# Five reorderings in a two-model transformer kernel: modulation sums on TensorE, latents pipelined, roots first, vectors and weight loads asked for earlier

## The chip, the cores and the metric

The kernel runs on 1 core of one Trainium2 chip. The metric is the device time of one execution in microseconds (us). Of the kernel before, three runs are shown: 5057.23, 5058.7 and 5047.1 us, with a median of 5057.23 us. One execution was taken by the profiler, and its rows are quoted below.

The engines are named as the profile names them: PE is the matrix engine (TensorE) and PEld its weight loads, DVE is VectorE, ACT is ScalarE, POOL is GpSimd, SP is SyncE, which here only issues transfers. A "q" behind a name (ACTq, SPq) marks the issue of a transfer by that engine.

## The reference

A batch of one sequence of 256 tokens of width 1024 passes through two models, one after the other, all in float32.

```
first_block (2 layers), for tokens x and a context ctx of 256 tokens:
  m   = silu(c) @ w_mod + b_mod              # 6 vectors of 1024: shift, scale, gate, shift, scale, gate
  h   = rmsnorm(x) * g * (1 + scale) + shift
  z   = h @ w_in                             # cq 256, ckv 128, kr 32, fourier 256, pool 256, gates 3072
  q   = rmsnorm(cq) @ w_uq ; k, v = rmsnorm(ckv) @ w_ukv, rope on 32 columns
  att = softmax(q k^T) v over context and tokens, 8 heads
  x  += gate * ((g_a*(att@w_oa) + g_b*(fourier(z)@w_ob) + g_c*(pool(z)@w_oc)) @ w_out)
  x  += gate * peer(rmsnorm(x) * g2 * (1 + scale) + shift)
  # layer 0 does the same for ctx; layer 1 only needs keys and values of ctx
x = rmsnorm(x) * final_g
second_block (1 layer): the same frame, with m = silu(c_2) @ ada_w_2 + ada_b_2, z = h @ w_in_2 (3328
  columns), dilated attention and a bidirectional RWKV-7 recurrence in the place of the mix, then peer
peer(h): top 16 of 128 keys twice per head, top 16 of their sums, so 8 * 16 = 128 experts a token;
  y = sum_e softmax * gelu(down[e] . h) * up[e]      # each expert is a row of 1024 float32
```

## The kernel before, in words

The kernel is written by hand, engine by engine. A class `Walk` holds the order of the work as Python generators; `Vector`, `Tensor`, `Scalar`, `Pool` and `Sync` inherit it and write the instructions of one engine each. Every `yield` ends a unit. Each engine runs its own instructions strictly in the order in which they were written, and engines meet only in semaphores. Data lives in one SBUF tensor, `arena`, and PSUM is used as 8 banks of 512 columns (`ps`).

`weave(front, back, rate)` interleaves two stages, on every engine alike: after each unit of `front` it adds `rate` to a debt and takes a unit of `back` for each whole one. What is left of `back` comes after `front` has ended.

The stages in order of time, with the span's times of the profiled execution:

- Up to 136 us: constants, first norms, modulation vectors of layer 0, first columns of z.
- `start1`, to about 354 us: `qkv` for the four tiles of 128 tokens (tokens 0 and 1 and context 2 and 3), then `attend`. It is woven with `modvec`, which computes the remaining modulation vectors of layer 0 on PE: 8 matmuls with two columns of stationary data and 512 moving columns for each vector of 512.
- Branches, gates, `project`, `modulate` and the first queries of the experts, to about 560 us. `project` adds gate * (mixed @ w_out) to x. `modulate` normalises x, applies scale and shift, and transposes the result.
- The first gather, to 2395 us: for each of 4 tiles, 128 rows of `down` and 128 rows of `up` are fetched for each of 128 tokens by POOL's indirect transfers (512 KB each); DVE takes the dot products, PE and DVE add the weighted rows. Woven behind it is the rest of layer 0 for the context and much of layer 1 for x.
- `x_second`, 2398 to 2669 us: layer 1 of the context tiles' keys and values (`modulate`, `tok_major`, `qkv` for tiles 2 and 3), `attend` with 16 heads' steps, `gate_first`, `project`. It is woven with `modsum` at a rate of 0.5, which computes the 12 modulation vectors of the second model.
- `modulate` for layer 1's experts, and the second gather, 2 tiles, to 3549 us. Woven behind it are the queries and then the first norm and z blocks of the second model for tile 0.
- Second model: `second_norm(1)`, `second_rows`, 7 times `z_block(1, j)`, attention and recurrence, to 4177 us; `project(2)`, `modulate(2)`, queries, and the third gather, to 5045 us.

What the change and the prediction's steps touch:

- `modsum` (Vector L795, Tensor L1492, Scalar L2207, Pool L2615). For each vector, POOL loads two halves of 1 MB each of `ada_w_2` into `wbuf[2]`, and DVE multiplies and adds four pieces of 128x512 of each half into an accumulator (8 instructions a vector). PE then sums over the partitions with one matmul against a column of ones (`K.small[:, 57:58]`), DVE adds the bias in `finish`, and ACT stores the vector to memory (`mod_scratch`). POOL's loads of a half wait for the half two before it to be read, and its load of the bias waits for `finish` of the vector before; the next loads are behind it on POOL.
- `qkv` (Vector L896, Tensor L1576, Scalar L2262). For one tile: normalise and scale the latent parts on ACT and DVE, transpose them on PE, copy them with a gain on ACT; multiply by `w_uq` and copy; rotate on DVE; transpose on PE; the same for the keys and values. All of a tile comes before the first of the next.
- `modulate` (Vector L853, Scalar L2239). ACT first asks for three rows of 1024, broadcast to 128 partitions (gain, scale, shift; `take_row`, `take_mod`), then squares and takes the root for the first tile. DVE waits for gain and scale, combines them, and then for each of the two tiles waits for ACT's sum of squares, scales, waits for the root, takes the reciprocal, and does two passes over 1024 columns. ACT squares the second tile after it has copied the first tile's transposes.
- `project` (Scalar L2362) asks for the gate row. There are four row buffers, used in turn; a row's load waits until the row four before it is done with.
- `second_rows` (Sync L2771) issues five small loads for the recurrence. On SP it stands ahead of the seven loads of `z_block(1, j)` (2 MB each), and it waits for the end of `second_norm(1)` on DVE:

```python
    def second_rows(self):
        K, A, S = self.K, self.K.A, self.S
        self.wait_ge(*K.marks["second_normed"])
        for d in range(2):
            self.e.dma_start(K.LW[0:64, d, :], A["w_decay_up_2"][0, d]).then_inc(S.rows_in, 16)
```

- `Sync.fetch` (L2669): a load into a slot waits until PE is done with what was in that slot, and for slot 2, which shares its memory with the gather's buffers, also until DVE has done its last dot product. The seven loads of `z_block(1, j)` use the three slots in turn, from slot 0.

The profile's line L1458 is the helper for every matmul, L1464 for every transpose, L720, L707, L713 and L715 for DVE's scalar_tensor_tensor, tensor_tensor and tensor_scalar, L2136 for every ACT operation.

## Time and profile before

| | before |
|---|---|
| median of the runs shown | 5057.23 us |
| runs | 5057.23, 5058.7, 5047.1 us |
| time of the profiled execution | 5047.09 us |
| its span, first to last instruction | 5045.3 us |
| PE busy | 3675.8 us, 73% |
| DVE busy | 2651.3 us, 53% |
| POOL busy | 1987.9 us, 39% |
| ACT busy | 811.5 us, 16% |
| mean granted PE clock | 0.823 of full |
| moved from memory | 1324.58 MB, 263 GB/s over the span |

The busy time of an engine is the time in which it executed, registers, waits and the issue of transfers left out. The profiled execution is 10.1 us below the median of the runs. The granted clock is given as a share of full speed: 0.50 is 1.2 GHz and 1.00 is 2.4 GHz, and a value between them is a stretch with some of both. In the page's slices (40 of 126 us each) a digit is tenths.

### The profile page before, as it was taken

How to read it: one execution, taken by the hardware profiler on the slowest of the kernel's cores; microseconds unless marked ns; L12 is line 12 of the kernel's file. 1: busy time of each engine (PE TensorE's matmuls, PEld its weight loads, DVE VectorE, ACT ScalarE, POOL GpSimd, SP SyncE). 2: the span in 40 equal slices, each digit the busy share in tenths (PEclk: the TensorE clock that was granted, in tenths of full speed). 3: DMA queues.
4: the chain of work that ended last, by engine and by line, in shares of the span. 5: the costliest groups of instructions: out<-in, count | busy, mean ns of one | idle time of the engine just before them, and what ended most of it. 6: DMA issues, size and time to landing. Idle time of an engine off the chain costs nothing.

```text
span 5045.3 us, 35079 instructions
## 1 busy us (share of the span) xinstructions
PE 3675.8 (73%) x10678; PEld 1851.5 (37%) x10678; DVE 2651.3 (53%) x5589; ACT 811.5 (16%) x1937; POOL 1987.9 (39%) x2088
## 2 busy tenths in 40 slices
PE   7679487887677888776465876667678985776776
PEld 3247343454342224431243422221356653322111
DVE  1211567455778335566445665566353333666676
ACT  1110112211111012111101111111131111111111
POOL 0000266554566444455102666466000000666665
PEclk9779799999789999876567999765879997899656
DMA  4235599999999999999535999899400004999998
GB/s 164 84 95 138 209 355 326 334 342 347 354 364 344 348 345 314 328 339 336 176 116 208 348 362 379 323 377 360 150 1 1 1 1 143 329 371 341 383 370 328
DMA packets 482032, 1328.13 MB, mean 263 GB/s; under 512 B 40396, under 2 KB 139980, under 8 KB 481336
## 3 DMA queue, kind: packets, MB, share of 16 engines
q0 software_dynamic: 301824, 1099.07, 58.6%
q1 hardware_dynamic: 173872, 204.09, 12.4%
q10 hardware_dynamic: 6152, 22.74, 1.2%
q8 instruction: 88, 1.44, 0.1%
q14 instruction: 96, 0.79, 0.0%
HBM read 1324.58 MB, written 1.17 MB: 263 GB/s over the span
## 4 chain that ended last, share of the span: by engine, by line
PE 33%; DMA 18%; issue 18%; DVE 13%; POOL 11%; SPq 2%; ACT 2%; another core or an unknown queue 1%; DVEq 0%; ACTq 0%; POOLq 0%
PE ps L1458 32%; POOL arena L2663 11%; DMA arena<-in_peer_up,arena 6%; DVE arena L720 4%; DVE arena L707 4%; DMA arena<-in_w_mod 3%; SPq L2675 2%; DMA arena<-in_peer_v,arena 2%; DMA arena<-in_peer_down,arena 2%; ACT arena L2136 2%; DMA arena<-in_w_oc 2%; PE ps L1464 1%; DMA arena<-in_ada_w 1%; DMA arena<-in_peer_u,arena 1%
## 5 line engine op out<-in xcount | busy, mean ns | idle before, releaser
L1458 PE MATMUL ps<-arena 128*128 128x512 f32 (+6 forms) x10100 | 3569.0, 506 | 1097.9 <-DMA arena<-in_peer_up,arena 309.1
L1458 PEld LDWEIGHTS ps<-arena 128*128 128x128 f32 (+3 forms) x10100 | 1762.9, 202 | 2847.5 <-issue 2002.0
L720 DVE SCALAR_TENSOR_TENSOR arena<-arena,ps 128x1024 f32<-128x1024 f32 x1024 | 1241.1, 1217 | 526.8 <-DMA arena<-in_peer_down,arena 271.0
L2663 POOL DMA_INDIRECT arena<-in_peer_down,arena x768 | 735.0, 957 | 1259.0 <-DVE arena L724 674.4
L2663 POOL DMA_INDIRECT arena<-in_peer_up,arena x768 | 741.4, 965 | 580.5 <-PE ps L1458 330.8
L2136 ACT ACTIVATE arena<-arena 128x128 f32<-128x128 f32 (+5 forms) x1250 | 448.0, 385 | 2211.7 <-issue 673.4
L2663 POOL DMA_INDIRECT arena<-in_peer_u,arena x256 | 244.5, 955 | 833.2 <-DVE arena L724 740.1
L720 DVE SCALAR_TENSOR_TENSOR ps<-arena,ps 128x512 f32<-128x512 f32 x508 | 383.1, 754 | 146.9 <-DMA arena<-in_peer_up,arena 90.0
L707 DVE TENSOR_TENSOR arena<-ps,arena 128x512 f32<-128x512 f32 (+3 forms) x198 | 135.5, 684 | 583.5 <-PE ps L1458 552.2
L2136 ACT ACTIVATE arena<-ps 128x512 f32<-128x512 f32 (+3 forms) x345 | 175.2, 508 | 1190.9 <-PE ps L1458 743.2
L1464 PE MATMUL ps<-arena 128*128 128x128 f32 (+2 forms) x578 | 126.7, 365 | 265.6 <-DVE arena L707 183.0
L2663 POOL DMA_INDIRECT arena<-in_peer_v,arena x256 | 242.1, 946 | 170.3 <-PE ps L1458 83.2
L707 DVE TENSOR_TENSOR arena<-arena 128x512 f32<-128x512 f32 (+9 forms) x412 | 252.1, 612 | 63.9 <-ACT arena L2136 42.8
L707 DVE TENSOR_TENSOR arena<-arena,ps 128x256 f32<-128x256 f32 (+2 forms) x136 | 74.4, 547 | 387.0 <-PE ps L1458 330.8
L1464 PEld LDWEIGHTS ps<-arena 128*128 128x128 f32 (+2 forms) x578 | 92.0, 182 | 339.4 <-issue 178.2
L2136 ACT ACTIVATE arena<-ps,arena 128x256 f32<-128x256 f32 (+2 forms) x140 | 71.2, 509 | 720.3 <-PE ps L1458 342.0
L720 DVE SCALAR_TENSOR_TENSOR arena<-arena 128x512 f32<-128x512 f32 (+6 forms) x151 | 110.0, 729 | 62.5 <-DMA arena<-mod_scratch 55.7
L2136 ACT ACT_TABLE_LOAD x88 | 112.9, 1283 | 98.1 <-DVE arena L715 42.2
L724 DVE COPY arena<-ps 128x512 f32<-128x512 f32 (+5 forms) x69 | 39.7, 575 | 161.8 <-PE ps L1458 148.0
L1066 DVE MAX8 arena<-ps 128x8 f32<-128x128 f32 x128 | 28.6, 286 | 121.3 <-PE ps L1458 106.5
L728 DVE TENSOR_REDUCE arena<-ps 128x1 f32<-128x512 f32 (+2 forms) x50 | 30.3, 606 | 109.4 <-PE ps L1458 89.1
L720 DVE DVE_READ_ACCUMULATOR arena<-arena,ps 128x1 f32 x1024 | 84.4, 82 | 0.0
(33 smaller groups left out, 507.9 us busy)
## 6 DMA issues: line engine op xcount, KB each, us to landing
arena<-in_w_mod SPq DMA_DIRECT2D x24, 2048.0 KB, 8.5
arena<-in_w_in SPq DMA_DIRECT2D x72, 512.0 KB, 5.5
arena<-in_w_in SPq DMA_DIRECT2D x14, 2048.0 KB, 12.9
arena<-in_w_pq SPq DMA_DIRECT2D x12, 2048.0 KB
arena<-in_ada_w POOLq DMA_DIRECT2D x24, 1024.0 KB, 7.5
arena<-in_w_out SPq DMA_DIRECT2D x8, 2048.0 KB, 11.5
arena<-mod_scratch ACTq DMA_DIRECT2D x26, 512.0 KB, 6.5
arena<-in_peer_down,arena POOLq DMA_INDIRECT x768
```

The lines of the kernel that those rows point to most:

```text
L707: self.e.tensor_tensor(o, a, b, op).then_inc(*(inc or self.inc(self.S.vec)))
L720: self.e.scalar_tensor_tensor(o, a, s, b, op0, op1, accum_out=accum).then_inc(*(inc or self.inc(self.S.vec)))
L724: self.e.tensor_copy(o, a).then_inc(*(inc or self.inc(self.S.vec)))
L728: self.e.tensor_reduce(o, a, AX, op).then_inc(*(inc or self.inc(self.S.vec)))
L1066: e.max(v[j][:, 0:8], src[j]).then_inc(*self.inc(S.vec))
L1458: return self.e.matmul(o, l, r, start=start, stop=stop)
L1464: ins = self.e.transpose(o, x, self.K.ident)
L2136: self.e.activation(o, i, f, bias=bias, scale=scale, accum_out=accum).then_inc(*(inc or self.inc(self.S.act)))
L2663: self.e.indirect_dma_start(out=o, out_offset=None, in_=table, in_offset=bass.IndirectOffsetOnAxis(ap=idx.bitcast(U32), axis=0)).then_inc( ...
L2675: self.e.dma_start(f(s.ap), src).then_inc(self.S.w[s.i], 16)
```

## The change

1. `modsum` becomes `modhalf`. The partial sums on DVE are gone: PE multiplies each of the 8 pieces of a vector's weights (128x512) by one column of silu(c_2), into one bank, two matmuls at the first and two at the second unit of each half. The half is marked as read by PE (`half_read`), not by DVE. DVE keeps the bias and ACT the store. The weave's rate goes from 0.5 to 0.55, with 50 units of `modhalf` in all.
2. `qkv` is cut into `latents`, `products` and `turns`, and a new `qkvs` orders them over the tiles: the next tile's latents stand between a tile's products and its turns, and the products of queries and keys stand together. The latents' root uses one column of `small` for queries and another for keys.
3. `modulate` takes both tiles' squares and roots first, then both tiles' passes.
4. `project`, for layer 1 and for the second model, asks for `modulate`'s three rows right behind the gate row (`take_vectors`), and `modulate` then asks for none.
5. `second_rows` moves on SP from ahead of the seven loads of `z_block(1, j)` to behind the third of them.

```diff
-        self.weave(x_second(), self.modsum(K.H2R, vectors), 0.5, rings=("most", "few"), slots=("two", "third"))
+        self.weave(x_second(), self.modhalf(K.H2R, vectors), 0.55, rings=("most", "few"), slots=("two", "third"))
...
+    def qkvs(self, l, m, jobs):
+        yield from self.latents(l, m, *jobs[0])
+        for n, job in enumerate(jobs):
+            yield from self.products(l, m, *job)
+            if n + 1 < len(jobs):
+                yield from self.latents(l, m, *jobs[n + 1])
+            yield from self.turns(l, m, *job)
...
         self.run(self.second_norm(1))
-        self.second_rows()
         for n, j in enumerate(blocks):
             self.run(self.z_block(1, j))
+            if n == 2:
+                self.second_rows()
...
@@ Vector.modsum -> modhalf @@
-            for k in range(4):
-                col = K.svb[:, 4 * half + k, c:c + 1]
-                if half == 0 and k == 0:
-                    self.ts(acc[n % 2], w[:, k, :], col, None, M, None)
-                else:
-                    self.stt(acc[n % 2], w[:, k, :], col, acc[n % 2], M, AD, inc=self.inc(S.acc_made) if half and k == 3 else None)
...
@@ Vector.modulate @@
+        for t in (2 * who, 2 * who + 1):
+            self.norm_scale(K.small[:, t:t + 1], D)
         for n, t in enumerate((2 * who, 2 * who + 1)):
-            self.norm_scale(K.small[:, t:t + 1], D)
             self.stt(K.H2[:, t, :], self.X(t), K.small[:, t:t + 1], gr, M, M)
...
@@ Tensor.modsum -> modhalf @@
+        for n, (l, j) in enumerate(vectors):
+            c = 0 if l < 2 else 2
             b = self.bank()
             self.wait_ge(*self.vacant(b))
-            self.wait_ge(*self.next(S.acc_made))
-            self.mm(b.ap[0:1, :], K.small[:, 57:58], K.arena[:, at + 1024 + 512 * (n % 2):at + 1536 + 512 * (n % 2)], True, True).then_inc(*self.fill(b))
+            for half in range(2):
+                self.halves_in += 1
+                w = K.wbuf[2][:, 2048 * half:2048 * half + 2048].rearrange("p (k n) -> p k n", n=512)
+                self.wait_ge(S.sums_in[half], 16 * ((self.halves_in + 1) // 2))
+                for k in range(4):
+                    i = self.mm(b.ap[0:1, :], K.svb[:, 4 * half + k, c:c + 1], w[:, k, :], half == 0 and k == 0, half == 1 and k == 3)
+                    if k == 1:
+                        yield
+                i.then_inc(*(self.fill(b) if half else self.inc(S.half_read)))
+                self.mark(("sums", self.halves_in))
+                yield
...
@@ Scalar @@
+    ahead = None
+
+    def take_vectors(self, l, g, i0, who):
         self.take_row(g)
         self.take_mod(l, who, i0 + 1)
         self.take_mod(l, who, i0)
-        for n, t in enumerate((2 * who, 2 * who + 1)):
+
+    def modulate(self, l, g, i0, who, HT):
+        K, S = self.K, self.S
+        if (l, i0) != self.ahead:
+            self.take_vectors(l, g, i0, who)
+        for t in (2 * who, 2 * who + 1):
             self.norm_scale(self.X(t), K.small[:, t:t + 1], K.H2[:, t, :])
+        for n in range(2):
...
     def project(self, l, who, MX, ty):
         self.take_mod(l, who, 2)
+        if l:
+            self.take_vectors(l, self.K.A["norm2_g"][l] if l < 2 else self.K.A["norm2_g_2"][0], 3, who)
+            self.ahead = l, 3
```

`latents`, `products` and `turns` hold the instructions that `qkv` held, cut at its yields; on ACT the copies of the transposes are in `turns`.

## Rows read from the trace of the kernel before

**Rows 1.** The page, 40 slices of 126 us: tenths of the transfer engines' time.
```profile
DMA  4235599999999999999535999899400004999998
```
**Rows 2.** Windows: stretch, length, busy us of each engine, PE clock, transfer share, GB/s.
```profile
2425.00:2452.00 27.00, 17.11 (x61) 10.40 (x62) 13.06 (x28) 5.04 (x15) 2.33 (x4) 0.75 0.34 117
2452.00:2622.00 170.00, 88.06 (x284) 56.93 (x284) 85.19 (x135) 19.13 (x42) 19.40 (x29) 0.58 0.38 136
```
**Rows 3.** Groups of instructions, 2452 to 2622: busy us, mean ns | idle before them.
```profile
L720 DVE SCALAR_TENSOR_TENSOR arena<-arena 128x512 f32<-128x512 f32 x70 | 52.7, 752 | 3.2
...
L713 DVE TENSOR_SCALAR arena<-arena 128x512 f32<-128x512 f32 x10 | 4.9, 488 | 53.6 <-DMA arena<-in_ada_w 53.6
```
**Rows 4.** Waits, 2452 to 2622: who waited for whom, us in total, times, longest.
```profile
POOL arena L2631 <- DVE arena L707: 144.2, 10, 18.2
```
**Rows 5.** Chain of waits: start, us, what; the first and last of nine loads.
```profile
2471.23 5.60 DMA arena<-in_ada_w
...
2601.20 5.62 DMA arena<-in_ada_w
```
**Rows 6.** A window in the attention of `start1`, which runs alone there.
```profile
300.00:345.00 45.00, 35.44 (x124) 28.45 (x125) 10.42 (x22) 8.65 (x21) 0.00 (x0) 0.52 0.33 79
```
**Rows 7.** Chain: a modulation vector of `start1`, then two heads' matmuls, two heads apart.
```profile
217.25 7.05 PE ps L1458 x16
...
314.97 3.79 PE ps L1458 x12
...
326.77 3.79 PE ps L1458 x12
```
**Rows 8.** Timeline of PE at full clock: matmuls of 256 and of 128 columns.
```profile
4239.34 16.46 PE L1458 MATMUL ps<-arena 128*128 128x256 f32 x64 [0.97 <-issue]
...
4256.27 14.97 PE L1458 MATMUL ps<-arena 128*128 128x128 f32 x72 [0.47 <-ACT arena L2136]
```
**Rows 9.** Chain, `qkv` of `start1`: the squares that begin tiles 0, 1 and 2.
```profile
136.50 0.52 ACT arena L2136 x2
...
158.27 0.52 ACT arena L2136 x2
...
188.21 0.41 ACT arena L2136 x2
```
**Rows 10.** Timeline, layer 1's `modulate`: start, us, engine, what, count, [idle before].
```profile
2669.59 0.36 ACTq L2156 DMA_DIRECT2D arena<-in_norm_g  x1
...
2672.19 1.28 ACT L2136 ACT_TABLE_LOAD   x1
...
2676.57 0.20 ACT L2136 ACTIVATE arena<-arena 128x1 f32<-128x1 f32 x1 [3.10 <-DVE arena L715]
...
2678.39 1.23 DVE L707 TENSOR_TENSOR arena<-arena 128x1024 f32<-128x1024 f32 x1
...
2682.48 1.06 ACT L2136 ACTIVATE arena<-arena 128x1024 f32<-128x1024 f32 x1
...
2684.28 1.28 DVE L720 SCALAR_TENSOR_TENSOR arena<-arena 128x1024 f32<-128x1024 f32 x1
```
**Rows 11.** Timeline, the second model's `modulate`: first request, first root.
```profile
4219.19 0.34 ACTq L2156 DMA_DIRECT2D arena<-in_norm_g  x1
...
4226.09 0.20 ACT L2136 ACTIVATE arena<-arena 128x1 f32<-128x1 f32 x1 [4.39 <-DVE arena L715]
```
**Rows 12.** Timeline behind `second_norm(1)`: the last copy of its transposes.
```profile
3563.17 0.60 ACT L2136 ACTIVATE arena<-ps 128x512 f32<-128x512 f32 x1 [0.26 <-PE ps L1464]
```
**Rows 13.** Chain: the first load of `z_block(1, j)`, from issue to landing.
```profile
3564.04 8.30 DMA arena<-in_w_in
```
**Rows 14.** Windows, POOL's fetches alone (x: 512 KB each), PE clock, transfer share, GB/s.
```profile
3250.00:3278.00 28.00, 15.02 (x16) 0.80 1.03 404
3278.00:3300.00 22.00, 13.16 (x14) 0.82 1.03 400
...
3450.00:3500.00 50.00, 34.49 (x37) 0.50 0.99 378
```

187 lines of the change are left out of this document (81 added, 106 removed).

## The prediction

> **What bounds the kernel now.** I read the page's slices first. The transfer engines stand at 9 tenths in 24 of 40 slices [rows 1]: those are the three gathers, about 2.9 ms. There a saved wait on PE, DVE or ACT is given back unless it shortens the gather itself. The low slices are the stages between the gathers, and the change works mostly there. So the question in each of them is which wait ends last.
>
> In `x_second` I read the windows, the groups and the waits. The window of its attention lasts 170 us; PE is busy for 88 us of it, at a clock of 0.58, DVE for 85 us [rows 2]. No engine is full. On DVE, `modsum` costs 52.7 + 4.9 us, and ahead of its first piece DVE stands still for 53.6 us waiting for `ada_w` [rows 3]: DVE runs in order, so the attention's maxima and copies stand behind that load. POOL waits 144.2 us for DVE's bias add before it may load on [rows 4]. It is one loop: bias add, issue, 5.6 us of load, a DVE half, the rest, bias add. Nine loads on the chain, the first at 2471.23 and the last at 2601.20, are eight turns of 16.2 us each [rows 5]. The attention goes at the pace of that loop.
>
> **Part 1, `modhalf`.** Removed: 96 DVE instructions of 0.75 us, and DVE's wait for the loads. Added: 96 matmuls with one stationary and 512 moving columns. With two stationary columns eight of them take 7.05 us at full clock (16 records, since each float32 matmul leaves two) [rows 7], so 1.76 us for the two of a unit. At half clock it is twice that.
>
> The new loop on POOL: a half of vector n may be loaded when PE has read the same half of n-1 and DVE has finished n-2. From there to the unit that needs it are three units of `modhalf`. At 0.55 units a step that is 5.5 steps of the attention. The load needs 5.6 us [rows 5] and about 1.3 us of issue. So it is hidden if a step lasts more than 1.3 us, and PE bounds.
>
> PE's share per head: alone, a head takes 5.9 us (two heads from 314.97 to 326.77) [rows 7], and PE is busy 35.4 of 45 us at clock 0.52 [rows 6], so 4.65 us a head. At full clock this is between 2.3 us (all of it halves) and 3.5 us, if the 12 small matmuls and transposes cost 14.97 / 72 = 0.208 us and the four records of 256 columns 16.46 / 64 = 0.257 us each [rows 8]. I take 3.1 us. A head is five steps, 2.75 units of `modhalf`, 4.85 us. Together 7.95 us, and 0.3 us for hand-overs that nothing covers: 8.2 us. PE's own waits for maximum, exponential and copy lie between those units, so they are covered. `modhalf` has done 6 of its 50 units in the 12 steps before the attention; the other 44 need 80 steps, 16 heads. 16 x 8.2 = 131 us, less 3 us for two last units without matmuls, and 3.5 us at each of the two tile ends: 135 us for the 170 us of now. **Minus 35 us.** Bounds: at best PE's lower figure with nothing uncovered, 16 x 7.15 = 114 us and the ends, 121 us (minus 49). At worst the two streams do not overlap: 16 x (5.9 + 4.85) = 172 us (plus 2).
>
> The clock is the premise. In this window PE is busy for 52% at clock 0.58, which is some 30% at full clock [rows 2], and gets mostly half speed. In the new loop it would be busy for over 90%. Between 4239 and 4271 us, with PE busy without a break, matmuls go at full speed [rows 8]. The Trainium skill speaks against it: "TensorE: Matmul & The Clock Gate", section "HAM oscillation — how this bites in real kernels", tells of a kernel with thin tiles in which each group of matmuls waits for its load, so that the clock falls at every wait and each group starts cold. By that rule this edit would put PE behind the `ada_w` loads that now stop DVE, and part of it would run at half speed. The trace has no such loop on PE; it is a rival below, priced from rows.
>
> Ahead of the attention, from 2398 to 2452: 13 us of pieces leave DVE, six units (11 us at full, 21 at half clock) come to PE, in part within its waits. With parts 2 and 3 here, minus 3 us, between minus 9 and plus 6.
>
> **Part 2, `qkvs`.** In `start1` a tile with queries and keys takes 158.27 - 136.50 = 21.8 us, and the next 29.9 us with a modulation vector within it [rows 9]. In the old order each tile's chain of root, transpose and copy for two parts (5 us) has PE idle, and the next tile waits for the copies of the last transposes. In the new order the squares run beside the products, keys' products follow the queries' at once, and the keys' rotation runs beside the queries' transposes. But DVE takes the next latents ahead of the rotation, so their chain moves and does not vanish. I count 3 us for each of the first two tiles and little for the rest: minus 6 us (0 to minus 9). The last vectors of `modvec` follow their own loads and end the stage with the attention; a gain before them moves them too. In the gathers' weaves it is behind transfers: 0, plus or minus 8, since blocks of DVE in that chain can hold up dot products.
>
> **Part 3, roots first.** In layer 1's `modulate` DVE ends the first tile's pass at 2678.39 + 1.23 = 2679.6 and begins the second's at 2684.28 [rows 10]: 4.7 us of waiting, because ACT squares the second tile (1.06 us from 2682.48) only after the copies. In the new order the second square begins when the first root is out; square, read-out, mean, root and reciprocal are then 2.0 us ahead of the first pass. The gap closes: minus 2.7 us at each exposed `modulate`. There are three apart from `x_second`'s: layer 0's at 512 us (the same instructions in the same order), layer 1's, the second model's. If DVE's first pass is what the queries wait for, nothing more is late: all four passes stand ahead of the last transposes either way.
>
> **Part 4, rows with the gate row.** Layer 1: the request is at 2669.59 and the first root at 2676.57 [rows 10]. With the rows there, the root waits for the square (1.25 us) and the table load of 1.28 us, which now hides behind the rows: root at 2672.2. Minus 4.4 us. Second model: request 4219.19, root 4226.09 [rows 11], no table load between; with the rows there, root at 4220.7: minus 5.4 us. There the three rows (1.5 MB) go out beside the first block of `w_out_2`, for which PE waits from the issue; at the 378 GB/s of [rows 14] they could cost 4 us, at fair halves less: plus 1.5 us, 0 to 4. In layer 1 the first half of `w_out` has long landed and `gate_first` covers the rows: 0. Sum of part 4: minus 8.3 us.
>
> **Part 5, weight loads ahead of `second_rows`.** Now the copies end at 3563.8 [rows 12] and the first load, issued at 3564.04, lands at 3572.3 [rows 13]. With three blocks loaded PE begins 8.5 us earlier. But slots 0 and 1 are free once PE has done the last blocks of tile 0, by about 3330, and SP would issue 4.2 MB right then, 200 us before the gather's end, into transfer engines at 0.99 of their time [rows 14]. With such loads in flight POOL fetched 30 rows in 50 us, without them 37 [rows 14]; 7 fetches of 1.35 us for about 4.4 MB of weights, so 9 us for these 4.2 MB. The third block waits for the last dot product, at 3512, and falls in the gather's tail, which is not full: 2 us. Plus 10.3, minus 8.5: **plus 2 us** (minus 6 if the gather has slack, plus 6 if the third block costs its full share). The Trainium skill, "DMA: Bandwidth & Descriptors", section "Where 436 GB/s comes from", puts loads from memory at a limit of about 358 GB/s per core; by it the 4.2 MB would cost 11.7 us. This trace shows 404 GB/s with both kinds in flight, so the limit as stated does not hold here, though the conclusion (moved, not saved) does.
>
> **Sum.** -35 - 3 - 6 - 3 x 2.7 - 8.3 + 2 = -58 us. The profiled execution took 5047.1 us and would take 4989; the median of the runs shown lies 10.1 us above it, and against it I forecast 5057.2 - 58 = **4999 us**.
>
> **The rivals.**
> - A, no overlap: the attention's latencies and the 4.85 us a head add up (172 us in place of 135). For it: PE is in order, so a late half holds up the attention on PE as it did on DVE. Against it: the units stand between a head's scores and its values, where PE idles. 4999 + 37 = 5036 us.
> - B, slower: PE stays at half clock in the weave, as by the skill's rule. A head then costs 4.65 + 9.7 = 14.4 us, 16 of them 230 us and the ends 7, against 170 now: 4999 + 102 = 5101 us. It decides under a clock of about 0.7: there 7.95 us of full-clock work a head become 11.4 us, and the 23 us of the other parts are used up. Against it: at half clock PE would be busy without a break, and [rows 7] show such a burst at full speed. If the clock only swings, half of it cold, it is about 5040 us.
> - C, the loads of part 5 cost no time in the gather: 4999 - 10 = 4989 us. Against it is the share of 0.99.
> - D, the change doesn't hide the rows and the roots: if `project` waits longer for `w_out` by all of the 4 us and the roots' order brings only half, 4999 + 7 = 5006 us.
>
> **How the numbers follow.** Forecast, with C and D within its spread: 0.76, from 4975 to 5022 (the attention 121 to 150 us, the gathers plus or minus 8). A: 0.12. The swinging clock: 0.07. B: 0.05. The range from 4972 to 5034 leaves out B, the swinging clock, part of A and a little below. A measurement of this kernel can tell about 0.3%, 15 us, from no change, so faster means under 5042 us: forecast, A and about half of the swinging clock: 0.91. Within 0.3%: 0.04. Slower: 0.05.
>
> **What would show it.** In the profile of the changed kernel: (1) from `tok_major` to `gate_first` no DVE instruction of 128x512 waits for `ada_w`; PE is busy over 85% at a clock over 0.9, and the attention takes about 135 us. PE waiting for `ada_w` for more than 20 us is A, a clock under 0.7 is B. (2) In both late `modulate` stages the first root comes within 3 us of the fence, the two square sums stand together, and no DVE gap of 4 us remains. (3) The first matmul of `z_block(1, j)` follows the copies within 0.2 us, and the second gather, from its first fetch to its last fold, is about 10 us longer; if it isn't, C. (4) `start1` ends 6 us earlier. The forecast is wrong if the third gather or the first changes by more than 10 us.

## The result and the profile after

The changed kernel takes 4968.11 us (median of 8 runs, 4955.52 to 4979.64) against 5057.37 us for the kernel before on the same chip. The ratio is 0.9825, with a 95% interval from 0.9809 to 0.9842: 89 us less, where 58 us were forecast. The forecast of 4999 us had the right sign and most of the mechanisms, but the time lies just below its range of 4972 to 5034 us.

The profiled execution of the changed kernel took 4983.19 us (span 4981.3), 64 us less than the profiled one of before. The medians differ by 89 us, because this execution lies 15 us above its median and that of before 10 us below. Lines of the kernel have moved in the changed one: the matmul helper is L1444, DVE's `stt` L730, `tt` L717, `ts` L723 and L725, the fence's memset L749.

The page of the changed kernel, the transfer slices that answer to [rows 1], and the clock:

```profile
PEclk9879799998789999876998998856778987999656
DMA  4235699999999999999638999998100005998998
```

The three gathers still fill the transfer engines. Between 2400 and 2770 us the slices are fuller (6, 3 and 8 in place of 5, 3 and 5), because `x_second` ends sooner.

Windows of the attention of `x_second` (columns as in [rows 2], to which it answers), then groups and waits in it (as in [rows 3] and [rows 4]), changed kernel:

```profile
2430.00:2551.00 121.00, 111.74 (x415) 42.01 (x413) 26.74 (x53) 17.41 (x40) 18.98 (x28) 1.00 0.51 170
...
L1444 PE MATMUL ps<-arena 128*1 128x512 f32 (+2 forms) x343 | 102.6, 443 | 6.8 <-DMA arena<-in_ada_w 5.2 <-DVE arena L734 0.8 <-ACT arena L2125 0.7
...
DVE arena L738 <- PE ps L1444: 64.5, 14, 7.8
POOL arena L2625 <- PE ps L1444: 60.4, 16, 7.7
```

PE is busy for 92% of it at the full clock of 1.00 (2.4 GHz), where it was 52% at 0.58. DVE has gone from 85 us to 27 us and waits for PE, as POOL does. No DVE instruction waits for `ada_w`; PE does, for 5.2 us in all.

Timeline of PE there, changed kernel (start us, us, operation, count):

```profile
2436.23 5.64 PE L1444 MATMUL ps<-arena 128*1 128x512 f32 x20 [2.84 <-DMA arena<-in_ada_w]
2441.80 0.66 PE L1450 MATMUL ps<-arena 128*128 128x128 f32 x4
2442.39 7.36 PE L1444 MATMUL ps<-arena 128*1 128x512 f32 x24
2449.68 0.66 PE L1450 MATMUL ps<-arena 128*128 128x128 f32 x4
2450.27 7.44 PE L1444 MATMUL ps<-arena 128*1 128x512 f32 x24
2457.64 0.66 PE L1450 MATMUL ps<-arena 128*128 128x128 f32 x4
2458.23 1.88 PE L1444 MATMUL ps<-arena 128*1 128x512 f32 x4
```

The transposes mark the heads: 7.9 and 8.0 us apart, with nothing uncovered between them. The last line is one unit of `modhalf`, 1.88 us for four records.

Timeline of layer 1's `modulate`, changed kernel (it answers to [rows 10]):

```profile
2598.85 0.06 DVE L749 MEMSET arena<- 1x1 f32 x1
...
2601.48 1.29 ACT L2125 ACTIVATE arena<-arena 128x1 f32<-128x1 f32 x2
...
2603.52 1.28 DVE L730 SCALAR_TENSOR_TENSOR arena<-arena 128x1024 f32<-128x1024 f32 x1
2604.91 1.23 DVE L717 TENSOR_TENSOR arena<-arena 128x1024 f32<-128x1024 f32 x1
2606.17 1.28 DVE L730 SCALAR_TENSOR_TENSOR arena<-arena 128x1024 f32<-128x1024 f32 x1
2607.49 1.23 DVE L717 TENSOR_TENSOR arena<-arena 128x1024 f32<-128x1024 f32 x1
2608.66 0.06 DVE L749 MEMSET arena<- 1x1 f32 x1
```

The four passes of DVE stand together; the gap of 4.7 us before the third is gone. The root comes 2.6 us behind the fence instead of 7.1. From fence to fence it is 9.8 us.

The end of the second gather and the start of `z_block` (windows, then timeline), and the first load of `w_out_2` in the chain, changed kernel:

```profile
2611.00:3484.00 873.00, 593.30 (x1208) 232.70 (x1208) 534.65 (x1135) 127.78 (x324) 490.17 (x512) 0.80 0.93 349
...
3483.91 0.06 DVE L749 MEMSET arena<- 1x1 f32 x1
...
3495.89 4.28 PE L1444 MATMUL ps<-arena 128*128 128x512 f32 x5 [0.78 <-ACT arena L2125]
...
4111.65 13.59 DMA arena<-in_w_out
```

The first matmul begins 0.1 us behind the end of the last copy, for which PE stood still for 0.78 us; in [rows 13] it waited 8.3 us more. The load of `w_out_2` takes 13.59 us beside the rows.

Stages are measured here from fence to fence (a fence is the point between two stages at which DVE and ACT wait for each other), or to the first load behind one. "`start1`, the rest" holds the 60 us ahead of `qkv`, from 76 us on, and the attention. In us:

| stage | before | after | difference | forecast |
|---|---|---|---|---|
| `start1`, `qkv` and vectors | 76.7 | 60.2 | -16.5 | -6 |
| `start1`, the rest | 216.6 | 215.0 | -1.6 | 0 |
| branches and gates | 113.9 | 112.3 | -1.6 | 0 |
| layer 0's `modulate` | 18.9 | 15.9 | -3.0 | -2.7 |
| first gather | 1864.0 | 1865.7 | +1.7 | 0 |
| `x_second` | 242.0 | 192.8 | -49.2 | -38 |
| layer 1's `modulate` | 17.3 | 9.8 | -7.5 | -7.1 |
| second gather to first z matmul | 882.6 | 884.2 | +1.6 | +2 |
| z blocks, attention, recurrence | 604.5 | 615.8 | +11.3 | 0 |
| `project(2)` | 45.2 | 48.8 | +3.6 | +1.5 |
| second model's `modulate` | 17.2 | 8.9 | -8.3 | -8.1 |
| third gather | 806.0 | 811.8 | +5.8 | 0 |

The rows with a forecast sum to minus 79 us; those with a zero take 16 us more in this pair of profiles. Together that is the 64 us between the spans, but for 0.3 us in small pieces. The experiments ask which of these differences are real.

### The profile page after: what moved, and what is told of

Same layout as the page of the kernel before. It is cut to its first block, busy times and chain, and to the rows that moved or that the text cites. A ratio compares the mean times of both kernels' runs of the same rounds, so it can differ in the third digit from the quotient of the medians.

```text
span 4981.3 us, 35297 instructions
## 1 busy us (share of the span) xinstructions
PE 3715.6 (75%) x10846; PEld 1842.7 (37%) x10846; DVE 2583.5 (52%) x5492; ACT 811.1 (16%) x1937; POOL 1987.7 (40%) x2088
## 3 DMA queue, kind: packets, MB, share of 16 engines
q1 hardware_dynamic: 173872, 204.09, 12.4%
## 4 chain that ended last, share of the span: by engine, by line
PE 34%; DMA 18%; issue 18%; POOL 11%; DVE 11%; SPq 3%; ACT 2%; another core or an unknown queue 2%; DVEq 0%; ACTq 0%; POOLq 0%
PE ps L1444 33%; POOL arena L2661 11%; DMA arena<-in_peer_up,arena 6%; DVE arena L717 4%; DVE arena L730 3%; SPq L2673 3%; DMA arena<-in_w_mod 3%; DMA arena<-in_peer_v,arena 2%; DMA arena<-in_peer_down,arena 2%; ACT arena L2125 2%; DMA arena<-in_w_oc 2%; DMA arena<-in_peer_u,arena 2%; PE ps L1450 1%; DMA arena<-mod_scratch 1%
## 5 line engine op out<-in xcount | busy, mean ns | idle before, releaser
L1444 PE MATMUL ps<-arena 128*128 128x512 f32 (+10 forms) x10268 | 3617.0, 504 | 1035.5 <-DMA arena<-in_peer_up,arena 321.1
L1444 PEld LDWEIGHTS ps<-arena 128*128 128x128 f32 (+4 forms) x10268 | 1760.3, 198 | 2836.1 <-issue 2097.1
L730 DVE SCALAR_TENSOR_TENSOR arena<-arena,ps 128x1024 f32<-128x1024 f32 x1024 | 1241.4, 1217 | 537.9 <-DMA arena<-in_peer_down,arena 284.9
L730 DVE SCALAR_TENSOR_TENSOR ps<-arena,ps 128x512 f32<-128x512 f32 x508 | 383.1, 754 | 154.4 <-DMA arena<-in_peer_up,arena 100.8
L717 DVE TENSOR_TENSOR arena<-ps,arena 128x512 f32<-128x512 f32 (+3 forms) x198 | 135.5, 684 | 587.5 <-PE ps L1444 560.1
L717 DVE TENSOR_TENSOR arena<-arena 128x512 f32<-128x512 f32 (+9 forms) x412 | 252.0, 612 | 63.5 <-ACT arena L2125 44.3
L717 DVE TENSOR_TENSOR arena<-arena,ps 128x256 f32<-128x256 f32 (+2 forms) x136 | 74.5, 547 | 395.0 <-PE ps L1444 353.1
L2125 ACT ACTIVATE arena<-ps,arena 128x256 f32<-128x256 f32 (+2 forms) x140 | 71.2, 509 | 678.1 <-PE ps L1444 330.1
L730 DVE DVE_READ_ACCUMULATOR arena<-arena,ps 128x1 f32 x1024 | 84.3, 82 | 0.0
L730 DVE SCALAR_TENSOR_TENSOR arena<-arena 128x1024 f32<-128x1024 f32 (+6 forms) x67 | 46.9, 699 | 48.2 <-DMA arena<-mod_scratch 44.9
```

Of the source, the lines that this page charges most:

```text
L717: self.e.tensor_tensor(o, a, b, op).then_inc(*(inc or self.inc(self.S.vec)))
L730: self.e.scalar_tensor_tensor(o, a, s, b, op0, op1, accum_out=accum).then_inc(*(inc or self.inc(self.S.vec)))
L1444: return self.e.matmul(o, l, r, start=start, stop=stop)
L2125: self.e.activation(o, i, f, bias=bias, scale=scale, accum_out=accum).then_inc(*(inc or self.inc(self.S.act)))
```

## The experiments

All kernels ran against the kernel before on their own chip. What part of the gain an edit holds is read from the ratios (a difference of 0.001 is 5 us); their intervals are 0.0015 to 0.0026 to each side, so a difference of two of them is known to some 12 to 16 us. The stages, where instructions repeat to 0.1 us, say more than the medians.

**The changed kernel again.**

> The changed kernel once more, unaltered. In its first profile the stage from the z blocks to project(2), which no edit touches, took 615.8 us against 604.5 before, at a granted clock of 0.76 against 0.94 in the window where it was lost. Theory 1 (chance of the clock): this execution shows the stage between 603 and 616 us, and not at 615.8 again; the other stage lengths repeat within 2 us (start to gates 275, x_second 193, layer 1's modulate 42, project and modulate of the second model 58 us). Theory 2 (the change itself shifts the stage, by its code or by the later loads of second_rows): 615 to 617 us again. Ratio to the kernel before 0.981 to 0.985.

4965.88 us, ratio 0.9820 (0.9803 to 0.9836). Its attention in `x_second`, a window of the profile:

```profile
2428.00:2558.00 130.00, 119.54 (x431) 44.09 (x429) 27.44 (x53) 20.44 (x45) 19.79 (x30) 0.99 0.53 178
```

The clock is again at full, and the stage takes 131.3 us in place of 128.3. So the result repeats, and 3 us of the attention are chance. The z stage took 608.3 us here, 7.5 us less than in the first profile, with the same code.

**Part 2 undone.** Each tile's latents, products and turns, queries first and keys after, as before:

```diff
-        yield from self.latents(l, m, *jobs[0])
-        for n, job in enumerate(jobs):
-            yield from self.products(l, m, *job)
-            if n + 1 < len(jobs):
-                yield from self.latents(l, m, *jobs[n + 1])
-            yield from self.turns(l, m, *job)
+        for tt, z, QT, KT, VV in jobs:
+            yield from self.latents(l, m, tt, z, QT, KT, VV)
+            if QT is not None:
+                yield from self.products(l, m, tt, z, QT, None, None)
+                yield from self.turns(l, m, tt, z, QT, None, None)
+            if KT is not None:
+                yield from self.products(l, m, tt, z, None, KT, VV)
+                yield from self.turns(l, m, tt, z, None, KT, VV)
```

> The changed kernel with the old order inside qkvs: per tile latents, queries' products, queries' turns, keys' products, keys' turns (all five parts of the change but part 2). Theory 1 (the order alone made start1 shorter): the stage from start1 to the gates goes from 275.2 back to 293 us (+18), x_second from 193 to 195 or 196, the gather stages move by less than 3 us; total +18 to +22 us, near 4988 us. Theory 2 (my forecast of the order was right with 6 us, and the rest of start1's gain came from the clock or the roots): +5 to +9 us, near 4976 us.

4999.99 us, ratio 0.9880 (0.9859 to 0.9902). The fences in the timeline of DVE that begin and end `qkv` in `start1`, first of this kernel, then of the changed one:

```profile
135.87 0.06 DVE L751 MEMSET arena<- 1x1 f32 x1
212.54 0.06 DVE L751 MEMSET arena<- 1x1 f32 x1
```

```profile
135.41 0.06 DVE L749 MEMSET arena<- 1x1 f32 x1
195.60 0.06 DVE L749 MEMSET arena<- 1x1 f32 x1
```

76.7 us against 60.2: the order is worth 16.5 us in `start1` alone. By the ratios part 2 is worth 0.0055, some 28 us, give or take 14. The other weaves show little of the rest: `x_second`'s `qkv` took 19.2 us against 17.4, and the first gather 1867.4 us, within its spread. The 18 us that the stages show lie within the interval.

**Part 2 by halves.** Queries and keys merged, but each tile's latents only when the tile before is done:

```diff
-        yield from self.latents(l, m, *jobs[0])
-        for n, job in enumerate(jobs):
+        for job in jobs:
+            yield from self.latents(l, m, *job)
             yield from self.products(l, m, *job)
-            if n + 1 < len(jobs):
-                yield from self.latents(l, m, *jobs[n + 1])
             yield from self.turns(l, m, *job)
```

> The changed kernel, with queries' and keys' products of a tile together and their turns together, but the next tile's latents only after the tile's turns. Theory 1 (both halves of the new order pay): the merge spares each of the two tiles with queries about 3.6 us (the keys' products run on from the queries', the keys' rotation beside the queries' transposes), 7 us, and the early latents spare about 2.5 us at each of three borders, 8 us with the clock: stage start1 to gates about 283 to 286 us. Theory 2 (only the early latents pay): 293 us. Theory 3 (only the merge pays): 275 us.

4987.16 us, ratio 0.9862 (0.9843 to 0.9881). The fences in its timeline:

```profile
133.95 0.06 DVE L747 MEMSET arena<- 1x1 f32 x1
205.10 0.06 DVE L747 MEMSET arena<- 1x1 f32 x1
```

71.2 us: the merge alone brings 5.5 us of the 16.5, the early latents 11.0. Windows of the stage show what they are made of: the old order, the merge alone, the changed kernel.

```profile
135.90:212.50 76.60, 48.68 (x115) 18.94 (x116) 23.06 (x70) 12.93 (x37) 0.00 (x0) 0.71 0.19 64
```

```profile
134.00:205.10 71.10, 46.66 (x115) 17.62 (x116) 23.09 (x69) 12.94 (x37) 0.00 (x0) 0.71 0.20 69
```

```profile
135.40:195.60 60.20, 42.26 (x115) 18.21 (x116) 23.16 (x71) 12.95 (x37) 0.00 (x0) 0.80 0.24 82
```

The same 115 matmul records keep PE busy for 48.7, 46.7 and 42.3 us. In the new order the granted clock is 0.80 and not 0.71, and so it is in the nine other runs that have this order. So 4.4 of the 11.0 us that the early latents bring are PE's clock, and 6.6 us are shorter waits. Timelines of DVE and PE, first with the merge alone, then of the changed kernel:

```profile
146.31 3.19 DVE L715 TENSOR_TENSOR arena<-arena 128x128 f32<-128x128 f32 x12
...
157.86 14.05 PE L1442 MATMUL ps<-arena 128*2 128x512 f32 x28
```

```profile
151.78 3.19 DVE L717 TENSOR_TENSOR arena<-arena 128x128 f32<-128x128 f32 x12
...
157.69 11.70 PE L1444 MATMUL ps<-arena 128*2 128x512 f32 x28
```

At the end of the first tile the chain only moves, as the forecast held: DVE takes the second tile's latents first and begins the rotation 16.4 us behind the fence in place of 12.4, and PE begins its next 28 matmul records 22.3 us behind the fence in place of 23.9. That is a gain of 1.6 us. The other 9.4 us come behind it: 2.4 us in those 28 records, which go at the higher clock, and the rest in the later tiles, in part by the clock again and in part because PE goes from the last transposes of one tile straight into the products of the next. The last load of `w_mod` in the chain follows 17 us earlier, first in the old order, then in the changed kernel:

```profile
208.73 8.52 DMA arena<-in_w_mod
```

```profile
191.78 8.54 DMA arena<-in_w_mod
```

**Part 1 undone.** The sums of `x_second` on DVE again, with PE's column sum and the old rate of 0.5:

```diff
-        self.weave(x_second(), self.modhalf(K.H2R, vectors), 0.55, ...)
+        self.weave(x_second(), self.modhalf(K.H2R, vectors), 0.5, ...)
...
+            for k in range(4):
+                col = K.svb[:, 4 * half + k, c:c + 1]
+                if half == 0 and k == 0:
+                    self.ts(acc[n % 2], w[:, k, :], col, None, M, None)
+                else:
+                    self.stt(acc[n % 2], w[:, k, :], col, acc[n % 2], M, AD, ...)
```

> The changed kernel with part 1 undone: partial sums on DVE, one summing matmul, rate 0.5. Theory 1 (part 1 made nearly all of x_second's gain of 49 us; roots and qkvs have 5 us of it): x_second 192.8 + 42 to 45 = 235 to 238 us, DVE waiting for ada_w some 50 us in its attention, clock under 0.65 there; total +42 to +46 us, near 5012 us. Theory 2 (my forecast's 35 us for the attention was right, and the rest came from ahead of it by the other parts): x_second 228 us, +35 us.

5009.6 us, ratio 0.9905 (0.9890 to 0.9921): 0.008, some 40 us. Its window and a wait:

```profile
2424.00:2596.00 172.00, 87.94 (x287) 56.95 (x288) 87.10 (x139) 20.52 (x45) 20.97 (x31) 0.61 0.38 135
...
DVE arena L723 <- DMA arena<-in_ada_w: 53.8, 10, 6.5
```

The attention is at 170.3 us, DVE waits 53.8 us for `ada_w` and PE's clock is 0.61, all as in [rows 2] and [rows 3]. So the 42 us of this stage, and the clock of 1.00, come from part 1 and from nothing else in the change.

**Half of the products of part 1.** Two of the four pieces of each half are left out of the sums, so the modulation vectors of the second model are incomplete; the loads are all there:

```diff
-                for k in range(4):
-                    i = self.mm(..., half == 1 and k == 3)
+                for k in (0, 1):
+                    i = self.mm(..., half == 1 and k == 1)
+                    if k == 0:
+                        yield
...
```

> The changed kernel with only 4 of the 8 matmuls of each modulation vector of the second model; the pieces 2 and 3 of each half are left out of the computation, the loads stay. Theory 1 (in the new attention of x_second PE bounds): 48 matmuls less, about 40 of them in the attention, 35 us at 0.88 us each; the attention falls from 128 to 131 us by 20 us or more, until the clock or the loads (11 vectors of at least 8 us) bound it. Theory 2 (the loads bound already): it falls by less than 8 us and PE waits for ada_w by 25 us more.

4959.46 us, ratio 0.9813 (0.9789 to 0.9838). Window and waits of its attention:

```profile
2428.00:2532.00 104.00, 84.42 (x324) 38.42 (x322) 24.93 (x49) 16.29 (x37) 17.67 (x26) 0.89 0.51 173
...
PE ps L1444 <- DMA arena<-in_ada_w: 22.2, 12, 5.8
```

The attention takes 119.4 us, 9 us less than in the first profile and 12 less than in the second. 44 units lose one matmul each of 0.86 us (at full clock its two records start 0.43 us apart), 38 us of PE's work, and at least 26 us of it do not come off: PE now waits 22.2 us for the loads, and its clock falls to 0.89. The result lies between the two theories. In the changed kernel PE bounds, but not by far; the loop of loads stands some 10 us behind it. This is also where the Trainium skill's "TensorE: Matmul & The Clock Gate", "HAM oscillation — how this bites in real kernels", can be weighed: matmul groups that each wait for a load run partly cold, at the lower clock. In this run, with such waits, the clock is 0.89; in the changed kernel, nearly without them, it is 1.00. The direction agrees, the size is small.

**The kernel before again.**

> The kernel before once more, unaltered, for a second profile. In the first one two stages that no edit touches were shorter than in all five profiles of the changed kernel and its variants: z blocks to project(2) 604.5 us against 608 to 616, and the third gather 806 against 810 to 815. Theory 1 (the first profile fell on a quick execution, so that the difference of the profiles hides 10 us of the gain): here the stage takes 608 to 616 and the third gather 809 to 815 us, span 5052 to 5062. Theory 2 (the change costs 5 to 10 us in these stages): 604 to 605 and 805 to 807 us again, span 5045 to 5047. start1 to its last fence, 60 us in the new order, is 76.7 us again in both.

5049.82 us, ratio 0.9996 (0.9981 to 1.0011). Its stages repeat those of the first profile to 0.6 us, but for `x_second` (240.3 us, 1.7 less) and the first gather: 1873.3 us against 1864.0. The z stage took 603.9 us and the third gather 806.6, so the second theory came true for both: they are as short as in the first profile of before, and shorter than in any profile with the change. Over the twelve profiles of the changed kernel and its variants, the first gather took 1848 to 1877 us. This one stage can move the time of an execution by 15 us to either side, so the two profiles of before and the first two of after don't settle a difference there.

**Part 5, loads held back.** SP waits until the gather's last rows are folded before it issues the blocks of tile 1:

```diff
+        if t:
+            self.wait_ge(self.S.tile_done, 6)
```

> The changed kernel, in which SP waits for the second gather's last fold (tile_done) before the first load of z_block(1, j). The loads stay ahead of second_rows, and 12 us of norm and transposes lie behind the fold. Theory 1 (loads in a full gather cost it their bytes, 10 us): from layer 1's queries to the fold's fence 862 to 864 us in place of 869 to 872, and the first z matmul is 12 to 13 us behind the fence, as in the changed kernel, since 8.3 us of load hide under the norm; total 8 to 10 us less, 4957 us. Theory 2 (the gather had slack, and its 10 us are chance): 869 to 872 us again and no gain. Theory 3 (the load lands late, with three at once): first z matmul 16 us or more behind the fence, so a gain of 4 us.

4969.86 us, ratio 0.9833 (0.9812 to 0.9854). Window of the gather, then timeline:

```profile
2609.00:3471.00 862.00, 585.94 (x1208) 232.88 (x1208) 535.02 (x1135) 128.10 (x325) 489.61 (x512) 0.81 0.92 346
...
3470.40 0.06 DVE L749 MEMSET arena<- 1x1 f32 x1
3470.48 4.24 SPq L2673 DMA_DIRECT2D arena<-in_w_in  x3
...
3482.38 4.56 PE L1444 MATMUL ps<-arena 128*128 128x512 f32 x5 [0.78 <-ACT arena L2125]
```

From the first load behind `modulate` to the fold's fence it is 861.2 us, not 872.2. The first profile of the changed kernel is the longest here, though: the eight others in which the early loads are issued have 867.9 to 870.0 us. So the early loads cost the gather 7 to 11 us, where 10.3 were forecast. And the start of `z_block` keeps its gain: three loads issued at the fence land while the transposes and copies run, and the first matmul is still 12.0 us behind the fence. The stage is 7 to 11 us shorter, the median is not: the z stage, whose code is the same, took 616.3 us, and 5 executions don't tell 11 us from nothing.

**Part 4, the second model's rows later.** The three rows are asked for when PE has the first block of `w_out_2`:

```diff
         if l:
-            self.take_vectors(l, ..., 3, who)
             self.ahead = l, 3
+        if l == 1:
+            vectors()
...
+                b = self.bank()
+                if l == 2 and c == 0 and i == 1:
+                    self.wait_ge(*self.full(b))
+                    vectors()
```

> The changed kernel, in which ACT asks for the second model's three modulate rows when the second pair of matmul groups of project(2) has begun (its second bank full), and not beside the first block of w_out_2. Theory 1 (the three rows delayed w_out_2 by their share of the transfer engines): project(2) from its fence to the next is 45 us in place of 48.8, and modulate stays at 8.9 us; total 3 to 4 us less, hardly seen in the total. Theory 2 (the longer wait for w_out_2 was chance or the gate row): 48.8 us again.

4970.18 us, ratio 0.9834 (0.9811 to 0.9858). The first load of `w_out_2` in its chain:

```profile
4103.64 9.89 DMA arena<-in_w_out
```

9.89 us and not 13.59. `project(2)` is back at 45.0 us, and `modulate` stays at 8.9 us. The rows cost that load 3.7 us, more than the 1.5 us taken and nearly the upper bound of 4.

**Both mends.**

```diff
+        if t:
+            self.wait_ge(self.S.tile_done, 6)
...
+                if l == 2 and c == 0 and i == 1:
+                    self.wait_ge(*self.full(b))
+                    vectors()
```

> The changed kernel with both mends of the two earlier runs: the weight loads of tile 1 wait for the last dot product, and the second model's rows are asked for once PE has the first block of w_out_2. Theory (both contentions are real and add up): second gather from its first fetch to the last fold 862 us in place of 872, first matmul of z_block 12 us behind the fold, project(2) 45.0 us in place of 48.8; median 14 us under the changed kernel's 4968, so 4954 us. Rival G (given back: the run with the held loads alone showed the gather 10 us shorter in its profile but no shorter median, 4969.9): the stages show the same 14 us, but the median stays within 4 us of 4968, because the untouched recurrence behind the gather is 8 to 12 us longer by its clock when it starts earlier. It is told by that stage: from the first z matmul to w_out_2, 604 to 608 us by the theory, 616 us by the rival.

4961.64 us, ratio 0.9809 (0.9787 to 0.9831). The stages show both: 860.6 us to the fold's fence, 12.0 to the first matmul, `project(2)` 45.3 us, together 15 us less than in the first profile of the changed kernel and 11 to 13 less than in the others. The z stage took 616.5 us, as the rival had it, but in the changed kernel it took 615.8 and 608.3 us, so it is not this mend that it pays for. The median is 6.5 us under the first one of the changed kernel and the intervals of the ratios overlap. It is the shortest complete version tried; that it beats the changed kernel is shown in its stages and not in its time.

**Part 3 undone.** The second tile's mean and root follow the first tile's copies again:

```diff
-        for t in (2 * who, 2 * who + 1):
+        for n, t in enumerate((2 * who, 2 * who + 1)):
             self.norm_scale(K.small[:, t:t + 1], D)
-        for n, t in enumerate((2 * who, 2 * who + 1)):
             self.stt(K.H2[:, t, :], self.X(t), K.small[:, t:t + 1], gr, M, M)
...
```

> The changed kernel with part 3 undone: the second tile's mean and root follow the first tile's scaled copies again, with the rows still asked for early. Theory (the roots' order is worth 2.7 us wherever a modulate is exposed, beside the rows' own gain): layer 0's modulate 15.9 + 3.0 = 18.9 us, layer 1's 9.8 + 2.7 = 12.5 us, the second model's 8.9 + 2.7 = 11.6 us, x_second's some 3 us longer; median 4968 + 11 = 4979 us. Rival (with the rows there early the first root comes so soon that ACT squares the second tile behind the copies and the whole gap of 4.7 us opens): 14.5 and 13.6 us in the two late ones; median 4984 us. Rival (with the rows there the order of the roots no longer matters, the gains had one cause): 9.8 and 8.9 us stay, and only layer 0 and x_second lose; median 4974 us.

4978.99 us, ratio 0.9849 (0.9825 to 0.9872). Timeline of layer 1's `modulate`:

```profile
2592.31 1.06 ACT L2124 ACTIVATE arena<-arena 128x1024 f32<-128x1024 f32 x1
...
2594.12 1.29 DVE L730 SCALAR_TENSOR_TENSOR arena<-arena 128x1024 f32<-128x1024 f32 x1
```

The square of the second tile stands behind the copies again, and DVE waits from 2589.4 to 2594.1. The stages grow by 2.7 (layer 0), 3.1 (layer 1), 3.0 (second model) and 3.4 us (`x_second`): the first theory, 11 to 12 us, and the median lies there too. The gains of parts 3 and 4 are separate. By the ratio alone (0.0024, 12 us) the gain of part 3 is not clear of the noise; the stages show it.

**Part 4 undone.** The rows are asked for at the fence ahead of `modulate`:

```diff
-        if l:
-            self.take_vectors(l, ..., 3, who)
-            self.ahead = l, 3
```

> The changed kernel with part 4 undone: the three rows are asked for at the fence ahead of modulate, for layer 1 and for the second model. Theory (forecast of part 4): layer 1's modulate 9.8 + 4.4 = 14.2 us, the second model's 8.9 + 5.4 = 14.3 us, project(2) back from 48.8 to 45.2 us; together 6 us, median 4974 us. Rival (the rows and the roots share their gain, so that each alone brings nearly all of it): the two stages 11 us or less, and with project(2) at 45 the median does not move or falls, 4966 us.

4985.82 us, ratio 0.9846 (0.9824 to 0.9868). Timeline of DVE in layer 1's `modulate`:

```profile
2602.38 0.06 DVE L749 MEMSET arena<- 1x1 f32 x1
2608.21 1.23 DVE L730 SCALAR_TENSOR_TENSOR arena<-arena 128x1024 f32<-128x1024 f32 x1 [5.77 <-DMA arena<-mod_scratch]
```

DVE waits 5.77 us for the rows. The stages are 14.5 us (+4.7) and 14.5 us (+5.6), `project(2)` is at 45.3 us: together 6.8 us, as the theory has it. The median is 12 us higher than that, within the noise of 5 executions; its z stage took 621.3 us in the profile.

**Part 5 undone.**

```diff
+        self.second_rows()
         for n, j in enumerate(blocks):
             self.run(self.z_block(1, j))
-            if n == 2:
-                self.second_rows()
```

> The changed kernel with part 5 undone: second_rows stands ahead of the weight blocks of tile 1 again. Theory (moved, not saved): second gather 862 us to its last fold, the first z matmul 20.5 us behind it, together 1.6 us less than now; median 4966 us. Rival L (the length of the untouched recurrence follows from how its first products start: the two profiles of the kernel before show 604 us, those of the changed one 608 to 616): it comes back to 604 us here and the median falls to about 4956 us. Rival F (the loads in front are a gain in the unprofiled executions): median 4976 us.

4974.92 us, ratio 0.9823 (0.9797 to 0.9849). Timeline, fence and first matmul of `z_block`:

```profile
3483.19 0.06 DVE L748 MEMSET arena<- 1x1 f32 x1
...
3503.74 2.07 PE L1443 MATMUL ps<-arena 128*128 128x512 f32 x2 [9.33 <-DMA arena<-in_w_in]
```

861.5 and 20.5 us, 882.1 in all, against 884.2 in the first profile of the changed kernel and 880 to 882 in the eight others with the early loads. Part 5 is worth nothing either way: moved, not saved. The z stage did not come back to 604 us but took 621, so its length does not follow from how it starts.

## Why the prediction was right and where it was wrong

**The premise, PE's clock: right.** The chance of 0.76 lay on PE at full clock. The window has 1.00, a head takes 7.9 us where 8.2 were worked out, rival B (0.7 or less) and the swinging clock are out, and with 5.2 us of waits for `ada_w` in place of the 20 that were named, so is A.

**Part 1 in the attention: the gain 3 to 7 us too small.** The stage went from 171.0 to 128.3 us (131.3 in the second profile, 128.1 to 131.6 in the other kernels with `modhalf` whole) where 135 was forecast. The mis-sized terms are the 0.3 us of hand-overs a head and the 3.5 us at each tile end, 12 us together: 16 x 7.95 = 127 us is nearly all there is. That other waits cover them is likely and was not measured by itself. Ahead of the attention it is minus 7.1 us in the first pair of profiles, not 3, and minus 4 to 7 over all of them; `modulate` went from 26.7 to 20.2 us. The six units that come to PE there cost nothing: this stretch took 45 to 48 us with them and 48.4 us in the run without part 1.

**Part 2: the step that failed.** 16.5 us where 6 were forecast, outside the range of 0 to 9. The merge alone brings 5.5 us, about all that was forecast. The step that failed is what the forecast gave to the early latents, which was nothing: "their chain moves and does not vanish", and "little for the rest" of the tiles. They bring 11.0 us. Against the run with the old order, counted from one tile's first product on PE (or the vector woven ahead of it) to the next, the four tiles are 5.1, 8.1, 2.6 and 0.6 us shorter, where 3, 3 and little were forecast. Two things were missing. One is PE's clock, for which the forecast had no term in this stage: the same 115 records take 42.3 us at 0.80 in place of 48.7 at 0.71, 6.4 of the 16.5 us. The other is the waits of the later tiles, 10 us with those of the merge. At the first tile's end the sentence holds: the rotation starts 4.0 us later and PE gains only 1.6 us. Whether the shorter waits raise the clock was not tried apart from them. The attention of `start1` came out 2.5 us shorter besides (138.1 to 135.6), but it took 135.3 to 141.0 us over the twelve profiles with the change or most of it, so nothing follows from that.

**Part 3: right.** 2.7 us forecast at each place, 3.0 at layer 0, and 2.7 to 3.4 in the run without it.

**Part 4: the gains right, one cost too small.** 4.4 and 5.4 us forecast, 4.7 and 5.6 in the run without it. The cost of the rows beside `w_out_2` was 3.7 us, not 1.5; the run with the rows later shows it. Rival D holds in this term alone. In the medians part 4 (11 us) is not clear of the noise; the stages show it.

**Part 5: the mechanism right in both terms, the cost somewhat too large.** Plus 10.3 and minus 8.5 were forecast. The first profile has plus 10.1 and minus 8.5 (862.1 to 872.2, 20.5 to 12.0), but its closeness is luck: the eight others with the early loads have plus 6 to 8. Each term goes when its cause is taken away: the cost in the run with the held loads, both in the run with part 5 undone. Together they are between plus 2 and minus 3 us, so "moved, not saved" holds, and rival C, no cost at all, is out.

**The sum.** In the first pair of profiles the misjudged terms are 10.5 us in part 2, 11 in `x_second` (6 to 10 by the other profiles), 1.3 in the modulates and part 5, and 2.1 lost in part 4: 21 us of the 31 between 4999 and 4968. The other 10 us can't be placed, and more than they: the stages with a forecast of 0 were 16 us longer in that pair. The profiled execution lay 15 us above its own median, but that does not take them away. Two profiled executions lay at the median of their kernels, that with the held loads (4969.81) and that with the rows later (4970.18 us), and their z stages took 616.3 and 608.3 us, 4 to 12 us more than before. So something that the stages do not show makes up for it. The first gather, with its spread of 29 us, is wide enough to hide it; that it does is not shown.

**Two untouched stages are longer in every profile.** Between two fences of the recurrence, where the same 366 matmul records stand alone, two profiles of before and the first of after have:

```profile
3772.50:3838.80 66.30, 55.41 (x366) 47.38 (x366) 25.88 (x50) 17.20 (x38) 0.00 (x0) 0.92 0.00 1
```

```profile
3778.90:3846.90 68.00, 57.10 (x366) 47.95 (x366) 25.90 (x50) 17.19 (x38) 0.00 (x0) 0.90 0.00 1
```

```profile
3695.50:3775.80 80.30, 70.34 (x366) 59.76 (x366) 26.00 (x51) 17.20 (x38) 0.00 (x0) 0.72 0.00 1
```

DVE and ACT do the same work in the same time; PE's clock is 0.92 and 0.90 before and 0.72 after, and that is 12 to 14 us. In the eleven other profiles with the change or most of it the stretch took 76.7 to 83.5 us, mostly at one of a few lengths (76.7 twice, 80 three times with the first, 82 four times, 83.5 twice). The z stage as a whole took 604 us twice before, and 608 to 621 us in twelve profiles with the change or most of it. Undoing any one part did not bring 604 back. Why the clock falls there is open: it was not tried to undo two parts together, or to give PE work in its gaps there. The third gather is longer too, by less: from the last fence to the end 809.0 and 809.6 us before, 811 to 818 us in the twelve. Its cause was not looked for. Before has only two profiles, so chance is not ruled out for either.

The parts by the ratios, each as what its removal takes away from 0.9825: part 1 40 us, part 2 28, part 3 12, part 4 11, part 5 nothing. They add up to 91 us, about the 89 that all bring together, but each is known to some 12 to 16 us only, so for parts 3 to 5 the stages decide.

## What to carry to other kernels

When a loop of loads passes through an engine that others stand behind, move the consumer to the engine with the idle time, and price it at the clock it will have once it is busy: full work on PE came with full clock here (92% busy at 1.00). When latents, roots or other short chains of several engines open each tile, ask for the next tile's chain ahead of this tile's last step, and do not assume that it only moves: look at PE's clock in the stage as well as at the waits. Loads set into a stage that is bound by transfers cost there about what they saved behind it; held until the last consumer of that stage was done, they cost it nothing here and landed in time, though the median did not show the difference.

## What the runs showed of the hardware

- One and the same stretch of 366 matmul records took 66.3 us at a granted clock of 0.92 and 80.3 us at 0.72, DVE and ACT unchanged. The edit did not touch this stage, and whether the 14 us are its work stayed open.
- The order of instructions alone changed the clock: the 115 matmul records of `qkv` took 48.7 us at 0.71 in the old order and 42.3 us at 0.80 in the new one, with 0.80 in all ten runs that have it.
- A profiled execution lay up to 29 us above its kernel's median (4990.28 against 4961.64, both mends) and up to 15 us below it (4963.95 against 4978.99, part 3 undone). The first gather alone, bound by transfers, spread over 29 us (1848 to 1877).
- 2.1 MB in a block of `w_out_2` landed in 9.89 us alone and in 13.59 us beside three rows of 512 KB from another engine's queue: 3.7 us for 1.5 MB, nearly what the 378 GB/s of [rows 14] give for them.
